# V weights and group 1's x tiles loaded ahead of the q, k and U weights, with the pooling map multiplied into the U weights on the chip

## The diff under test

The order of the loads becomes: x tiles 0 and 1, the gain column, V piece 0, x tiles 2 and 3, V piece 1, x tiles 4 to 7, then q/k pieces, and the U weights last. V of groups 0 and 1 is projected before or between the q and k units, and group 1's norms get the highest priority. The casts of V piece 0 are held until x tile 3 has been scaled. The dependence of a matmul on cast weights is now for each of the eight chunks of a piece. The U weights arrive transposed (`w_ut`), are cast to bf16, and are multiplied on TensorE with the pooling map `w_pool` (32 matmuls of 128x128); the gain is applied when that product leaves PSUM. So `pool_mix` no longer copies its differences out and multiplies them by the map. The pooling constants come as bf16 (0.39 MB instead of 1.05 MB in float32), with `w_pool` as a transfer of 0.26 MB of its own. Scores of the attention keep their order by a dependence, and the scheduler gets another seed and a smaller shake.

```diff
-SEED, SHAKE = 21, 0.3
+SEED, SHAKE = 923, 0.15
...
-        WCH = [("qk", i) for i in (0, 2, 1, 3)] + [("vu", i) for i in range(4)]
-        wslot = [0, 1, 2, 3, 4, 5, 0, 1]
+        WCH = [('vu', 0), ('vu', 1), ('qk', 0), ('qk', 2), ('qk', 1), ('qk', 3), ('ut', 0), ('ut', 1)]
+        wslot = [2, 3, 0, 1, 4, 5, 1, 4]
...
-                    256, dict(dve="cast", act="sb"), rd=[sb, buf("gcol")], **W(first, db))
+                    256, dict(dve="cast", act="sb"), rd=[sb, buf("gcol")], wr=[db], deps=scaled[:] if n == 0 else ())
+        def fold_u(n):
+            i = WCH[n][1]
+            for gg in range(2):
+                g = 2 * i + gg
+                sc.either(dict(act=lambda e, gg=gg, g=g: e.copy(out=utb[:, g, :], in_=wsu[wslot[n]][:, gg, :]),
+                               dve=lambda e, gg=gg, g=g: e.tensor_copy(out=utb[:, g, :], in_=wsu[wslot[n]][:, gg, :])),
+                          1024, dict(act="sb", dve="x2"), rd=[buf("ws%d" % wslot[n])], wr=[buf("utb%d" % g)],
+                          deps=ws_all(2))
+            for c in range(0, 8, 2):
+                u = Use(rest[0])
+                for cc in range(2):
+                    for gg in range(2):
+                        g = 2 * i + gg
+                        fold_mm[0:] = [op("pe", lambda e, cc=cc, gg=gg, g=g, c=c, u=u: e.matmul(
+                            bk[u.ids[0]][:, cc * 256 + gg * 128:cc * 256 + gg * 128 + 128],
+                            lhsT=utb[:, g, (c + cc) * 128:(c + cc + 1) * 128], rhs=wpool[:, g, :], start=True, stop=True),
+                           rd=[buf("utb%d" % g), buf("wpool")], n=128, **W(cc == gg == 0, u.b[0]))]
+                for cc in range(2):
+                    dst = wvu[1][:, c + cc, i * 256:(i + 1) * 256]
...                 # the product leaves PSUM times gcol, on DVE or ACT, 256 columns
         for tt in range(4):
+            if tt == 2:
+                dma("sp", "c0", [(gcol, gcol_d)], wr=[buf("gcol")], nbytes=4096)
+                load_w(0)
             first_x(tt)
...
-        load_w(0)
         load_w(1)
+        for tt in range(4, 8):
+            first_x(tt)
+        load_w(2)
         dma("sp", "rp0", [(rpt[0], rope_d[0])], wr=[buf("rp0")])
...
+            if tt == 3:
+                scaled.append(xb.w[-1])
...
-                df = diffs[g % 2]
-                sc.either(dict(act=lambda e, df=df, b=b: e.copy(out=df, in_=bk[b[0].ids[0]]),
-                               dve=lambda e, df=df, b=b: e.tensor_copy(out=df, in_=bk[b[0].ids[0]])),
-                          512, rd=[b[0].b[0]], wr=[buf("df%d" % (g % 2))])
-                op("pe", lambda e, g=g, df=df, b=b: e.matmul(bk[b[1].ids[0]], lhsT=wpool[:, g, :], rhs=df, start=True, stop=True),
-                   rd=[buf("df%d" % (g % 2)), buf("poolc")], wr=[b[1].b[0]])
...
-        qk_all(0)
-        dma("pool", "c2", [(b16v(aPL, 1024), poolc_d)], wr=[buf("poolc")], deps=[xsrc[5][1].w[-1]], nbytes=1048576, cast=True)
-        for n in range(4, 8):
+        for n in range(4, 6):
             cast_w(n)
-        rest[0] = HI4
-        vu(0, 0)
-        vu(0, 1)
-        rest[0] = ALL8
-        norms(1)
+        load_w(6)
+        load_w(7)
+        lw = buf("ws%d" % wslot[7]).w[-1]
+        bulk.append(lw)
+        vu(0, 0)
+        qk_some(0, (("k", 0), ("q", 0)))
+        sc.base = P_LEAD
+        norms(1)
+        sc.base = P_PREP
+        vu(1, 0)
+        qk_some(0, (("k", 1), ("q", 1)))
+        dma("sp", "c2", [(f32v(aPL, 768), poolc_d)], wr=[buf("poolc")], deps=[lw], nbytes=393216)
+        for n in range(6, 8):
+            fold_u(n)
+        vu(0, 1)
...
```

More of the change, by code:

```diff
@@ L359, in build @@
     w_qk_d = din("w_qk", [4, 128, 8, 256])
-    w_vu_d = din("w_vu", [4, 128, 8, 256])
+    w_vu_d = din("w_vu", [2, 128, 8, 256])
+    w_ut_d = din("w_ut", [2, 128, 2, 1024])
+    w_pool_d = din("w_pool", [128, 512])
     w_out_d = din("w_out", [D, D])
@@ L371, in build @@
     blk_d = din("blkind", [8, S])
-    poolc_d = din("poolc", [128, 2048])
+    poolc_d = din("poolc", [128, 768])
     idtri_d = din("idtri", [128, 2, 128])
@@ L403, in build @@
         wst = [f32v(a, 2048).rearrange("p (c n) -> p c n", c=8) for a in (aKT + 2048, aKT + 4096, aKT + 6144, aQT + 2048, aXS, aXS + 2048)]
+        wsu = [f32v(a, 2048).rearrange("p (g n) -> p g n", g=2) for a in (aKT + 2048, aKT + 4096, aKT + 6144, aQT + 2048, aXS, aXS + 2048)]
+        utb = b16v(aKT + 6144, 2048).rearrange("p (g n) -> p g n", g=4)
         QT = [b16v(aQT + i * 2048, 2048).rearrange("p (h n) -> p h n", h=8) for i in range(2)]
@@ L420, in build @@
         uring = b16v(aPL + 1024, 1280).rearrange("p (t n) -> p t n", t=5)
-        diffs = [b16v(aPL + 2304 + i * 256, 256) for i in range(2)]
         PT = [b16v(aPT + i * 256, 256) for i in range(8)]
@@ L526, in load_w, with ws_all, w_names @@
             kind, i = WCH[n]
-            src = w_qk_d[i] if kind == "qk" else w_vu_d[i]
+            src = {"qk": w_qk_d, "ut": w_ut_d, "vu": w_vu_d}[kind][i]
             k = wslot[n]
-            dma("sp", "ws%d" % k, [(wst[k], src)], wr=[buf("ws%d" % k)], deps=wst_al.get(n, ()), nbytes=1048576)
+            dma("sp", "ws%d" % k, [(wsu[k] if kind == "ut" else wst[k], src)], wr=[buf("ws%d" % k)], deps=wst_al.get(n, ()), nbytes=1048576)
+        def ws_all(k):
+            return buf("ws%d" % k).all()
+        def w_names(kind, i):
+            return ["w%s%d_%d" % (kind, i, c) for c in range(8)]
+        scaled = []
         def cast_w(n):
             kind, i = WCH[n]
-            st_, sb = wst[wslot[n]], buf("ws%d" % wslot[n])
+            st_ = wst[wslot[n]]
             for c in range(8):
                 dst = wqk[i][:, c, :] if kind == "qk" else wvu[i // 2][:, c, (i % 2) * 256:(i % 2) * 256 + 256]
-                db = buf("wqk%d" % i) if kind == "qk" else buf("wvu%d" % i)
-                first = c == 0
+                sb, db = buf("ws%d" % wslot[n]), buf("w%s%d_%d" % (kind, i, c))
                 sc.either(dict(
@@ L542, in cast_w @@
                                                              scale=gcol[:, c:c + 1])),
-                    256, dict(dve="cast", act="sb"), rd=[sb, buf("gcol")], **W(first, db))
+                    256, dict(dve="cast", act="sb"), rd=[sb, buf("gcol")], wr=[db], deps=scaled[:] if n == 0 else ())
+        fold_mm = []
+        def fold_u(n):
[17 more added lines that the diff above has]
+                    dst = wvu[1][:, c + cc, i * 256:(i + 1) * 256]
+                    sc.either(dict(
+                        dve=lambda e, cc=cc, c=c, u=u, dst=dst: e.tensor_scalar(
+                            out=dst, in0=bk[u.ids[0]][:, cc * 256:(cc + 1) * 256], scalar1=gcol[:, c + cc:c + cc + 1], scalar2=None,
+                            op0=ALU.mult),
+                        act=lambda e, cc=cc, c=c, u=u, dst=dst: e.activation(
+                            out=dst, in_=bk[u.ids[0]][:, cc * 256:(cc + 1) * 256], func=AF.Copy, scale=gcol[:, c + cc:c + cc + 1])),
+                        256, dict(dve="ptr", act="ptr"), rd=[u.b[0], buf("gcol")], wr=[buf("wvu%d_%d" % (2 + i, c + cc))])
         for tt in range(4):
+            if tt == 2:
+                dma("sp", "c0", [(gcol, gcol_d)], wr=[buf("gcol")], nbytes=4096)
+                load_w(0)
             first_x(tt)
@@ L550, in build @@
            n=256)
-        dma("sp", "c0", [(gcol, gcol_d)], wr=[buf("gcol")], nbytes=4096)
-        load_w(0)
         load_w(1)
+        for tt in range(4, 8):
+            first_x(tt)
+        load_w(2)
         dma("sp", "rp0", [(rpt[0], rope_d[0])], wr=[buf("rp0")])
         dma("sp", "c1", [(colp, colp_d), (hm, hm_d)], wr=[buf("c1")], nbytes=8000)
-        for n in range(2, 4):
-            load_w(n)
+        load_w(3)
+        dma("pool", "wpool", [(wpool.rearrange("p g n -> p (g n)"), w_pool_d)], wr=[buf("wpool")], deps=[buf("rp0").w[-1]], nbytes=262144, cast=True)
         def rsqrt(i, tt):
@@ L584, in prep_norm @@
             xb = buf("xn%d" % xi)
-            if tt < 8:
+            if 4 <= tt < 8:
                 op("act", lambda e: e.activation(out=xn[xi], in_=xa, func=AF.Square, accum_out=sq[0][:, tt:tt + 1]),
@@ L610, in src @@
                 return bkh[u.ids[0]].rearrange("p (c n) -> p c n", c=8)
[L612 to L616, removed]
+            parts = ((0, 4), (4, 8)) if tt == 3 and slack == 0.0 else ((0, 8),)
+            for k, (a, b) in enumerate(parts):
+                dst = HY[:, a:b, tt * 128:(tt + 1) * 128]
+                fns = dict(act=lambda e, a=a, b=b, dst=dst: e.copy(out=dst, in_=src()[:, a:b, :]),
+                           dve=lambda e, a=a, b=b, dst=dst: e.tensor_copy(out=dst, in_=src()[:, a:b, :]))
+                sc.either(fns, 128 * (b - a), dict(dve="x2"), rd=u.b, **W(k == 0, dst_b))
             return tr
@@ L629, in qk_unit @@
                                                           rhs=HY[:, c, G * 512:(G + 1) * 512], start=(c == 0), stop=(c == 7)),
```

(76 more changed lines are left out.)

1 line of the change is left out of this document (removed).

## What the kernel has to compute

```python
h = rmsnorm(x, norm_mix_pre)
proj = h @ w_in                       # (S, 2048): q 512 | k 512 | v 512 | u 512
q, k = rope(q), rope(k)
y_attn = moba_attention(q, k, v)      # 8 heads x 64, top 3 past blocks of 256 plus the own block
# pool mixer, group g of 4, window w = 2, 4, 8, 16:
#   diff_g = trailing_mean_w(u_g) - u_g
#   y_g = (diff_g @ w_pool[g] + b_pool_g) * pool_scale_g
mix = concat(y_attn, y_pool) @ w_out
x = x + rmsnorm(mix, norm_mix_post)
...                                   # then the gated MLP with a causal conv, 1024 -> 2 x 2816 -> 1024
```

## The kernel as it stood

| what | before |
|---|---|
| time, median of 3 (us) | 779.85 (778.41 to 781.25) |
| the profiled execution: its time / its span (us) | 778.44 / 776.9 |
| PE busy, share of the span | 755.6 us, 97% |
| DVE / ACT / POOL busy | 61% / 50% / 37% |
| DMA moved, mean rate | 99.21 MB, 128 GB/s |
| chain that ended last, PE's share | 90% |
| PE busy in 0 to 60 us / 60 to 160 us | 51.22 us / 96.92 us |
| DMA share of 16 engines in 0 to 60 us | 0.95, 272 GB/s |

### One profiled run, no edit

How to read it: one execution, slowest core, us unless ns; L and a number is a source line. 1 busy time by engine, 2 the same in 40 slices (tenths; PEclk the granted TensorE clock), 3 DMA queues, 4 the chain that set the end, 5 groups by cost and what they waited for, 6 DMA issues and landing times.

```text
span 776.9 us, 14836 instructions; the slowest of 8 cores (771.1 to 776.9 us)
## 1 busy us (share of the span) xinstructions
PE 755.6 (97%) x4850; PEld 382.0 (49%) x4850; DVE 476.9 (61%) x705; ACT 389.3 (50%) x627; POOL 290.6 (37%) x309
## 2 busy tenths in 40 slices
PE   7999999999999999999999999999999999999996
PEld 5475545556555555444444444444444444444443
DVE  4776767654454555687887771232777877772223
ACT  5565538368798989544444440211445454441111
POOL 1452452320334673475655562100343444321000
PEclk9899999999999999999999999999999999999998
DMA  8999368245359777667997666073444444001321
GB/s 250 321 244 222 83 180 182 58 75 92 105 134 192 197 159 188 110 139 155 170 194 121 116 117 102 28 243 109 109 82 81 71 70 80 0 1 57 116 91 63
DMA packets 62923, 99.21 MB, mean 128 GB/s; under 512 B 35840, under 2 KB 41728, under 8 KB 61824
## 3 DMA queue, kind: packets, MB, share of 16 engines
q1 hardware_dynamic: 50160, 65.49, 30.5%
q0 software_dynamic: 12688, 32.77, 25.2%
HBM read 100.99 MB, written 16.78 MB: 152 GB/s over the span
## 4 chain that ended last, share of the span: by engine, by line
PE 90%; DMA 3%; DVE 2%; issue 2%; POOL 1%; ACT 1%; SPq 0%; DVEq 0%; ACTq 0%; POOLq 0%
PE ps L912 39%; PE ps L1030 18%; PE ps L788 7%; PE ps L862 7%; PE ps L723 6%; PE ps L628 5%; PE ps L806 4%; DMA MEM<-w_qk 2%; PE ps L1023 1%; PE ps L793 1%; DMA MEM<-x 1%; DVE MEM L635 1%; DMA MEM<-MEM 1%; POOL MEM L641 1%; POOL MEM L643 0%
## 5 line engine op out<-in xcount | busy, mean ns | idle before, releaser
L912 PE MATMUL ps<-MEM 128*128 128x512 bf16 x1408 | 309.2, 379 | 0.0
L912 PEld LDWEIGHTS ps<-MEM 128*128 128x128 bf16 x1408 | 137.3, 98 | 163.0 <-issue 0.5
L923 ACT ACTIVATE MEM<-ps,MEM 128x1024 f32<-128x1024 f32 x88 | 106.0, 1204 | 146.9 <-PE ps L912 146.0
L802 ACT ACTIVATE MEM<-ps 128x512 bf16<-128x512 f32 (+1 forms) x320 | 150.8, 542 | 38.0 <-PE ps L793 13.1
L949 POOL TENSOR_TENSOR MEM<-MEM 128x1024 bf16<-128x1024 f32 x44 | 107.1, 2435 | 120.2 <-DVE MEM L936 81.2
L926 DVE SCALAR_TENSOR_TENSOR MEM<-ps,MEM 128x1023 f32<-128x1023 f32 x88 | 112.8, 1281 | 55.0 <-ACT MEM L923 54.5
L1030 PE MATMUL ps<-MEM 128*128 128x512 bf16 x660 | 142.8, 379 | 0.0
L929 DVE SCALAR_TENSOR_TENSOR MEM<-ps,MEM 128x1022 f32<-128x1022 f32 x88 | 112.7, 1281 | 8.2
L788 PE MATMUL ps<-MEM 72*128 72x512 bf16 (+1 forms) x320 | 102.5, 348 | 1.8 <-ACT MEM L802 1.3
L1030 PEld LDWEIGHTS ps<-MEM 128*128 128x128 bf16 x660 | 64.5, 98 | 77.9
L561 POOL TENSOR_SCALAR MEM<-MEM 128x1 f32<-128x1 f32 x63 | 15.6, 248 | 203.0 <-ACT MEM L1035 117.8
(11 more groups left out here) (100 smaller groups left out, 626.1 us busy)
## 6 DMA issues: line engine op xcount, KB each, us to landing
MEM<-w_up_r POOLq DMA_DIRECT2D x44, 512.0 KB, 5.6
MEM<-x SPq DMA_DIRECT2D x32, 512.0 KB, 5.7
x1s<-MEM SPq DMA_DIRECT2D x16, 512.0 KB, 5.2
MEM<-x1s SPq DMA_DIRECT2D x16, 512.0 KB, 4.4
out<-MEM SPq DMA_DIRECT2D x15, 512.0 KB, 2.6
MEM<-w_down POOLq DMA_DIRECT2D x22, 256.0 KB, 7.1
MEM<-w_qk SPq DMA_DIRECT2D x4, 1024.0 KB, 15.2
MEM<-w_vu SPq DMA_DIRECT2D x4, 1024.0 KB, 19.4
```

The costliest lines, as they stand in the source:

```text
L802: op("act", lambda e, c0=c0, u=u, p=p: e.activation(out=PT[p][:, c0:512], in_=bk[u.ids[0]][:, c0:512], func=AF.Exp, scale=SCALE), rd=u.b, ...
L912: mm = op("pe", lambda e, c=c, half=half, pr=pr, ws=ws, tb=tb: e.matmul(bk[pr.ids[tb]], lhsT=wu[ws][:, c, half * 128:(half + 1) * 128], rh ...
L923: op("act", lambda e, pr=pr, ch=ch, ts=ts: e.activation(out=tA[ts], in_=ps(pr)[:, :], func=AF.Identity, scale=cwb[:, ch, 2:3], bias=cwb[:, ...
```

## Timing with the edit

The edit hardly moved the run time (-0.24%).

The changed kernel takes 778.41 us (median), the kernel before, timed beside it, 780.95 us. The ratio of the two is 0.9976, 95% interval 0.9966 to 0.9986: 1.9 us off, where 4.6 us were forecast. A few executions of every kernel here are disturbed and far longer, and the ratios leave them out.

The account below looks back on a forecast made before the run. The prediction took TensorE, busy 97% of the span, to bound the kernel. Its terms, -1.7 (work) + 0.6 (later start) - 2.3 - 1.2 (gaps), summed to -4.6 us, so 775.2 us, range 770.5 to 780.0.

Parts of the forecast that it names:

- TensorE's work falls by 1.7 us through the fold: Pooling: sixteen 512-column matmuls go (3.5 us), 32 new ones of 128 columns cost 1.8 us; net 1.7 us saved.
- off the path: Pooling: the sixteen copies out of PSUM that go as well were taken to give no time.
- The first V matmul comes 0.6 us later, as it waits for x tile 3: Start: casts wait for x tile 3's scaling, so the first V matmul starts near 20.2 us instead of 19.58 us.
- The spell at half clock stays: After the first V matmul: the first 16 matmuls still take about 6.5 us instead of 3.5 us.
- 2.3 us of gaps between 20 and 48 us are filled: 19.58 to 48 us: V of two groups fills 2.3 us of some 2.6 us that TensorE waited for casts.
- 1.2 us more are won from 48 to 160 us: 48 to 160 us: group 1's tiles are there earlier, winning 1.2 us of a further 4 us idle.
- The strongest way to end slower: V tiles starve and group 0's pooling is delayed; two or three 2 us waits give 783 us; slower overall had 0.12.
- the net 2.9 us that the prediction had for start and gaps: Start and gaps up to 160 us: 0.6 us later start against 2.3 us and 1.2 us of gaps filled.

## Review

### Why the prediction was right in its direction and wrong in its size

The main cause of the measured outcome: the change takes off about 8 us, and a new stall between 70 and 85 us gives some 6 of them back. In the changed kernel the sum of squares of x tile 8, the first tile of group 2, stands in VectorE's fixed order ahead of the operation that frees the attention's PSUM bank. The load of tile 8, issued 8 us later than before (63.0 against 54.9 us), landed at 76.3 us on the slowest core, where it had landed at 61.1 us; TensorE waits 5.9 us there and then works for a while at 1.2 GHz instead of 2.4 (granted clock 0.77 in the stretch). With only the scheduler's estimate of the loads of group 2 put 7 us later, the kernel took 772.0 us against 778.4 us, and the kernel before took 779.9 us beside it. In the unedited kernel the core that waited 0.7 us has a span of 768.8 us, the one that waited 5.9 us 776.6 us.

In what follows the fold is the multiplication of the U weights by the pooling map. Point by point:

- *TensorE's work falls by 1.7 us through the fold.* The count of matmuls was right, and sixteen of the new ones took 1.06 us in one run. As a term it was too small: with the new order and no stall, leaving out the fold cost 6.7 us (two executions, no interval). Of the 7.3 us between the slowest cores of those two kernels, TensorE was busy 3.7 us and idle 3.6 us longer without the fold. The copies out of PSUM, which the prediction had called "off the path", were on it at one place of that plan: a matmul with the pooling map waited 1.2 us for its copy. The rest is open, and the comparison holds luck: it also changes the scheduler's random draw, and another draw alone made the kernel before 3.1 us slower.
- *The first V matmul comes 0.6 us later, as it waits for x tile 3.* The path was right; it came 1.0 us later (20.59 us on one core against 19.58 us on another; the cores spread from 19.5 to 20.8 us after the change and from 18.4 to 20.0 us before). The terms that the prediction names for it add up to 19.95 us (16.5 + 2.2 + 0.75 + 0.5), not to its 20.2 us. *The spell at half clock stays.* On the core that was read it did, 6.8 us before, and 6.8 us on the slowest core after. But five of the eight cores of the kernel before had none at the start, and every core has one of 3.4 or 6.8 us after the change. One core had been read for all. It cost little in the metric: with TensorE's idle time filled ahead of the first V matmul the kernel took 777.35 us, within 1.1 us of the change.
- *2.3 us of gaps between 20 and 48 us are filled.* Right: TensorE's idle time there went from 2.6 us to nothing.
- *1.2 us more are won from 48 to 160 us.* This is the step that failed. It reads "group 1's tiles are there earlier, and I take 1.2 us of it", and looked only at what the new order has ready sooner. (It starts from 4 us of idle time; the trace of before has 3.5 us there.) By stretch TensorE's busy time rose by 0.5 us (48 to 70 us), fell by 5.3 us (70 to 85 us) and rose by 1.4 us (85 to 160 us), so 3.4 us were lost where 1.2 us were to be won, and half clock for 6.8 us took some 3.4 us more. What comes sooner in the queue of loads puts something later. The U weights are last, in a staging slot that tiles 8 and 9 reuse and that is free only at 62.0 us, and a move of k stands ahead in SyncE's queue. That put off the issue of group 2's x tiles from 54.9 us on to 61.3 us on, and tile 8, which had been the first, became the third of the four.
- *The strongest way to end slower: norms and casts crowd VectorE and ScalarE, the late U weights delay group 0's pooling, two or three waits of 2 us.* Waits of that total came, by another path: on the slowest core it was one wait, for a load of group 2, and the engines that stood in it were idle meanwhile. The late U weights had their part, through their slot and not through the pooling. Either hold alone, the slot (free at 62.0 us) or the queue (first x tile at 61.3 us), would still have put tile 8 off by some 6 or 7 us, an estimate from these rows; no run tried it.

With the stall taken out, the slowest core's span was 7.0 us shorter than in the kernel before (769.9 against 776.9 us): 3.5 us less idle time, near the net 2.9 us that the prediction had for start and gaps, and 3.5 us less busy time, where it had 1.7 us. Without stall and without fold the two are as in the kernel before (busy 755.8 against 755.6 us, idle 21.4 against 21.3 us).

That the new seed explains the small gain is ruled out: it makes the kernel before slower, 783.2 against 780.1 us, and the changed kernel with the old seed took 780.4 us with the same stall, through ScalarE. Order of loads and seed together, without fold and stall, took 778.9 us, 1.2 us under the kernel before. How that splits is open: seed alone costs 3.1 us on the old order, and if the two added, the order would give 4.3 us, but the sum wasn't shown.

The stall is a wait behind a wait: the share of busy time didn't show it, 97% before and after and 98% at 772.0 us. The Trainium skill, "Perfetto Trace Analysis", § Identifying the Most-Contended Engine, calls TensorE's busy share a poor measure of how close a kernel is to its best, and gives the pipelining of matmuls as the reason. That the share tells little the trace bears out, with a move of 6 us behind one per cent; the reason no run here tests.

### What to carry to other kernels

When loads are reordered, list what now comes last, which buffer it lies in, and who loads into that buffer next; then look at what stands behind that next consumer on its engine. An operation that waits for a load, planned in an in-order engine's program ahead of one that frees a buffer of the bottleneck engine, puts the lateness of the load on the bottleneck: here 5.9 us. A plan made from modelled landing times needs a margin, as the load of tile 8 took 7.3 us on one core and 13.3 us on another of the same execution. Read every core's waits and clock, not the slowest core's alone. The spread of the spans by itself says little (771.1 to 776.9 us before, 768.8 to 776.6 us after); that wait and span rise together from core to core pointed at the stall.

### What the runs showed of the hardware

- The x tiles of group 2 were issued from 60.4 us on by core 5 and from 61.3 us on by core 7, in the same order with the same neighbours. The load of tile 8 was issued at 62.1 and at 63.0 us and took 7.3 and 13.3 us; the square that waits for it began at 69.5 and at 76.4 us. Why the same load took so much longer on one core was not tested and stays open.
- In the changed kernel a TensorE wait of 4.3 us or more near 72 us was followed by 3.4 or 6.8 us at half clock on all four cores that had one; no core with shorter waits fell. With the start filled, though, a core whose longest wait was 2.3 us fell as well, for 3.4 us, and with the old seed one whose wait was 2.7 us, for 6.8 us. The granted clock of the stretch from 70 to 85 us was 0.77 on core 7 and 1.00 on core 5. The Trainium skill, "TensorE: Matmul & The Clock Gate", § What's actually happening, says that the clock has these two levels and falls after idling; the trace agrees.
- Another seed of the scheduler alone moved a kernel by 0.4% (783.2 against 780.1 us), more than the whole change did.
